# A hybrid SSD and Hyena layer on eight cores: order of the opening, and of the last weight splits

**Trace summary.** How to read it: one execution, slowest core, us unless ns; L and a number is a source line. 1 busy time by engine, 2 the same in 40 slices (tenths; PEclk the granted TensorE clock), 3 DMA queues, 4 the chain that set the end, 5 groups by cost and what they waited for, 6 DMA issues and landing times.

```text
span 1311.5 us, 14392 instructions; the slowest of 8 cores (1275.2 to 1311.5 us)
## 1 busy us (share of the span) xinstructions
PE 1136.2 (87%) x5324; PEld 864.0 (66%) x5324; DVE 750.1 (57%) x1238; ACT 423.7 (32%) x773; POOL 311.2 (24%) x211
## 2 busy tenths in 40 slices
PE   2355656999999999999799999999999999996797
PEld 0233434888888888888666767767776767765443
DVE  1554404587767747666446657474656656474514
ACT  1333233233324424442332333324333333332100
POOL 0023242010011110100315143242505243342300
PEclk9766677788889999999899999999999999998687
DMA  9900000202121012110101111111101101159100
GB/s 285 308 1 0 0 5 28 65 22 64 48 69 37 21 33 60 26 37 20 42 15 53 37 33 36 48 41 37 52 21 52 37 28 41 43 153 244 35 0 32
DMA packets 40214, 72.57 MB, mean 55 GB/s; under 512 B 2634, under 2 KB 25356, under 8 KB 38992
## 3 DMA queue, kind: packets, MB, share of 16 engines
q1 hardware_dynamic: 39124, 70.67, 18.3%
q10 hardware_dynamic: 1020, 0.98, 0.3%
HBM read 68.75 MB, written 2.89 MB: 55 GB/s over the span
## 4 chain that ended last, share of the span: by engine, by line
PE 71%; DVE 14%; POOL 5%; ACT 5%; issue 3%; DMA 1%; ACTq 0%; DVEq 0%; POOLq 0%
PE banks L140 43%; PE banks L1036 5%; PE banks L1115 3%; PE banks L780 3%; PE banks L808 2%; PE banks L1047 2%; POOL buffer L611 2%; PE banks L756 2%; POOL buffer L645 2%; DVE buffer L1646 2%; DMA buffer<-in_filt_b 1%; PE banks L799 1%; PE banks L1135 1%; PE banks L840 1%; PE banks L732 1%
## 5 line engine op out<-in xcount | busy, mean ns | idle before, releaser
L140 PE MATMUL banks<-buffer,buffer 128*128 128x512 f32 (+1 forms) x3024 | 684.3, 384 | 44.7 <-POOL buffer L611 44.7
L140 PEld LDWEIGHTS banks<-buffer,buffer 128*128 128x128 f32 x3024 | 541.5, 196 | 159.4 <-POOL buffer L611 52.6
L611 POOL TENSOR_TENSOR buffer<-buffer,buffer 128x1024 fp32r<-128x1024 f32 x52 | 128.0, 2462 | 671.3 <-ACT buffer L1170 633.5
L1532 DVE SCALAR_TENSOR_TENSOR buffer<-banks,buffer,buffer 128x504 f32<-128x504 f32 (+2 forms) x124 | 86.8, 700 | 322.5 <-ACT buffer L1352 186.2
L1352 ACT ACTIVATE buffer<-banks,buffer 128x512 f32<-128x512 f32 (+1 forms) x72 | 54.3, 754 | 338.0 <-PE banks L140 338.0
L645 POOL TENSOR_TENSOR buffer<-buffer 128x384 f32<-128x384 f32 (+1 forms) x80 | 93.6, 1170 | 106.9 <-DVE buffer L1899 63.1
L1256 ACT ACTIVATE buffer<-banks,buffer 128x512 f32<-128x512 f32 (+1 forms) x52 | 37.8, 727 | 211.6 <-PE banks L140 168.3
L1533 DVE SCALAR_TENSOR_TENSOR buffer<-banks,buffer,buffer 128x504 f32<-128x504 f32 (+2 forms) x124 | 86.9, 701 | 4.4
L1036 PE MATMUL banks<-buffer,buffer 128*128 128x384 f32 x192 | 68.9, 489 | 10.0 <-DVE buffer L1919 10.0
L771 PE MATMUL banks<-buffer,buffer 128*64 128x512 f32 x64 | 30.6, 617 | 48.5 <-ACTq L1242 22.1
L1047 PE MATMUL banks<-buffer,buffer 128*128 128x512 f32 x128 | 61.4, 605 | 0.0
(11 more groups left out here) (187 smaller groups left out, 1290.4 us busy)
## 6 DMA issues: line engine op xcount, KB each, us to landing
buffer<-in_w_in SPq DMA_DIRECT2D x52, 512.0 KB, 4.4
buffer<-in_ada_w SPq DMA_DIRECT2D x8, 1024.0 KB, 19.6
buffer<-in_x_t SPq DMA_DIRECT2D x4, 2048.0 KB, 27.3
buffer<-in_w_out SPq DMA_DIRECT2D x8, 1024.0 KB, 14.2
buffer<-in_filt_w SPq DMA_DIRECT2D x24, 192.0 KB, 2.6
buffer<-in_ada_w SPq DMA_DIRECT2D x8, 512.0 KB, 3.9
buffer<-in_ctx_t SPq DMA_DIRECT2D x1, 1024.0 KB, 20.9
scratch_ys<-buffer SPq DMA_DIRECT2D x8, 128.0 KB, 4.1
```

Source lines behind the costliest of these rows:

```text
L140: ins = pe.matmul(out, w[:, a, k], x[b][:, k, at:at + width], start=(k == 0 and n == 0), stop=(k == KT - 1 and n == 2))
L611: done(pool.tensor_tensor(weights(n)[:, 1], w_raw, weights(n)[:, 0].bitcast(F32), ALU.subtract), "w_split")
L1532: done(dve.scalar_tensor_tensor(a[:, :, 1:row], b[:, :, 0:row - 1], c[:, 0:1], a[:, :, 1:row], ALU.mult, ALU.add), "tap_mid")
```

**Timings so far.**

| what | before |
|---|---|
| time, median of 3 runs | 1312.07 us (1311.99 to 1328.78) |
| the profiled execution's own time | 1313.26 us |
| its span, slowest of 8 cores | 1311.5 us |
| spans of the cores | 1275.2 to 1311.5 us |
| PE busy | 1136.2 us (87%) |
| DVE, ACT, POOL busy | 750.1, 423.7, 311.2 us |
| chain of waits, by engine | PE 71%, DVE 14%, POOL 5%, ACT 5%, issue 3%, DMA 1% |

**Task.**

```python
def rmsnorm(u, w):
    return u * rsqrt(mean(u * u, axis=-1) + EPS) * w

shift_x, scale_x, gate_x = split(silu(c) @ ada_w + ada_b, 3)       # modulation
shift_c, scale_c, gate_c = split(silu(c_ctx) @ ada_w + ada_b, 3)
p_x = (rmsnorm(x, norm_w) * (1 + scale_x) + shift_x) @ w_in        # 2048 tokens
p_c = (rmsnorm(ctx, norm_w) * (1 + scale_c) + shift_c) @ w_in      # 256 tokens
# filter network: three layers of sin(freq * (h @ w + b)), then w4 and a window
y_sx = ssd_mixer(conv(p_x), dt, states of p_c)                     # chunked scan, both directions
y_hx = x0 * bidir_fft_conv(x1 * v, filters)                        # Hyena part of p_x
x = x + gate_x * (concat(rmsnorm(y_sx * silu(z_s)), rmsnorm(y_hx * silu(z_h))) @ w_out)
return rmsnorm(x, final_norm_w)
```

**Patch.** In the opening the small tables of the filter network, the first two token quarters and the constants are loaded ahead of the modulation matrix, all by SyncE's queue. The first two quarters' squares stand between the network's layers, and they are normalised on GpSimd in all 8 tiles. `FUSED` and `PLAIN` become tables by quarter. The four squares of a quarter are added once in place of three times, and TensorE sums the three buffers that are left (for the context, both buffers, with no addition). The statistics of a quarter are taken two quarters ahead, with `spread` in the middle of `project_first`. In the last Hyena tile the weight tile X0 is loaded and split one step earlier, ZH is split before `complex_parts(KT - 1, 1)`, and the second half of `w_out` is loaded after the last weight tile.

```diff
-        FUSED = (1, 5, 7, 3, 4)
-        PLAIN = [k for k in K_ORDER if k not in FUSED]
+        PLAIN = {q: K_ORDER if q < 2 else (0, 2, 6) for q in range(QUARTERS)} | {CTX_Q: range(KT)}
+        FUSED = {q: [k for k in K_ORDER if k not in PLAIN[q]] for q in range(QUARTERS)}
...
-        BY_DVE = FIRST[0:2]
+        BY_DVE, BY_POOL = (0, 1), (2, 3)
...
-            for k in range(5):
-                load_ada(k)
+            sp.dma_start(c_pack, t["c_pack"]).then_inc(S["c_in"], 16)
+            for dst, name in ((feats, "k_feats"), (w1, "filt_w1"), (fb, "filt_b"), (w23, "filt_w23")):
+                sp.dma_start(dst, t[name]).then_inc(S["net_in"], 16)
             load_x(0)
-            for k in range(5, KT):
+            sp.dma_start(consts, t["k_consts"]).then_inc(S["consts_in"], 16)
+            load_x(1)
+            for k in range(KT):
                 load_ada(k)
...
+                    next_weights(n + 2)
                     wait_product(sp, (ct, V, 0))
-                    load_w_out(0)
-                    next_weights(n + 2)
+                    load_w_out(0, 0)
...
             next_weights(n)
+            for piece in range(4):
+                load_w_out(1, piece)
...
-                for n in range(1, squares_in(q)):
-                    pool.wait_ge(S["sq_done"], SQ_BEFORE[q] + n + 1)
-                    done(pool.tensor_tensor(stat_buffer(q, 0), stat_buffer(q, 0), stat_buffer(q, n), ALU.add), "added_pool")
+                pool.wait_ge(S["sq_done"], SQ_BEFORE[q] + 2)
+                done(pool.tensor_tensor(stat_buffer(q, 0), stat_buffer(q, 0), stat_buffer(q, 1), ALU.add), "added_pool")
...
-            take_roots(FIRST[0])
+            for q in FIRST[0:2]:
+                take_roots(q)
+                normalise(q)
...
             complex_parts(KT - 1, 0)
+            split(W_AT[(KT - 1, ZH)])
             complex_parts(KT - 1, 1)
-            split(W_AT[(KT - 1, ZH)])
...
             net_layer(0)
+            pe.wait_ge(S["p_step"], 2)
+            square_sums(0)
+            net_layer(1)
+            pe.wait_ge(S["consts_in"], 32)
+            spread(0)
+            square_sums(1)
             pe.wait_ge(S["silu_c"], 1)
-            modulation(0)
-            modulation(1)
-            net_layer(1)
-            modulation(2)
-            modulation(3)
+            for k in range(2):
+                modulation(k)
+            spread(1)
             net_layer(2)
-            modulation(4)
...
+            for k in range(2, KT):
                 modulation(k)
-            pe.wait_ge(S["consts_in"], 32)
-            spread(FIRST[0])
             columns()
+            pe.wait_ge(S["w_split"], 1)
+            project_dt(0)
+            square_sums(2)
+            project_first(0, lambda: spread(2))
+            project_dt(1)
+            square_sums(CTX_Q)
+            project_first(1, lambda: spread(CTX_Q))
+            project_dt(2)
+            square_sums(3)
+            project_first(2, lambda: spread(3))
+            project_dt(CTX_Q)
+            project((0, CTX_Q))
+            project_dt(3)
+            project_first(3)
...
+            net_layer(0)
+            for n in range(4):
+                square(0, n)
+            net_sines(0)
+            net_layer(1)
+            keep_means(0)
+            for n in range(4):
+                square(1, n)
+            net_sines(1)
+            keep_roots(0)
+            keep_means(1)
+            net_layer(2)
+            keep_roots(1)
+            net_sines(2)
...
-                split_behind(ct + 1, X1)
+                split_behind(*((ct + 1, X1) if ct + 1 < KT else (ct, X0)))
```

More of the change, by code:

```diff
@@ L375, in normed_by, with scaled_by, shifted_by @@
         def normed_by(q, k):
-            earlier = FIRST[:FIRST.index(q)]
-            return sum(KT if n == CTX_Q else len(PLAIN) for n in earlier) + (k if q == CTX_Q else PLAIN.index(k)) + 1
+            return sum(len(PLAIN[n]) for n in FIRST[:FIRST.index(q)]) + list(PLAIN[q]).index(k) + 1
+        def scaled_by(q, k):
+            return sum(len(FUSED[n]) for n in range(q)) + FUSED[q].index(k) + 1
+        def shifted_by(q, k):
+            return sum(len(PLAIN[n]) for n in range(q)) + list(PLAIN[q]).index(k) + 1
         def width_of(job):
@@ L418, in program @@
         SQ_BEFORE = {q: sum(squares_in(n) for n in FIRST[:FIRST.index(q)]) for q in FIRST}
-        BY_DVE = FIRST[0:2]
-        ADDS_BEFORE = {q: sum(squares_in(n) - 1 for n in FIRST[:FIRST.index(q)] if (n in BY_DVE) == (q in BY_DVE)) for q in FIRST}
+        BY_DVE, BY_POOL = (0, 1), (2, 3)
         def stat_buffer(q, n):
@@ L425, in stat_buffer, with summed_buffers, wait_added @@
             return stat[(i, i + 1, i + 2, i + 1)[n] % 3]
-        def wait_adds(eng, q, n):
-            after(eng, S["added_dve" if q in BY_DVE else "added_pool"], ADDS_BEFORE[q] + n)
+        def summed_buffers(q):
+            return [stat_buffer(q, n) for n in ((0, 2, 3) if q < QUARTERS else (0, 1))]
+        def wait_added(eng, q):
+            eng.wait_ge(S["added_dve" if q in BY_DVE else "added_pool"], (BY_DVE if q in BY_DVE else BY_POOL).index(q) + 1)
         def stat_columns(q):
@@ L504, in _ @@
             load_weights(0)
-            for q in FIRST[1:]:
+            for q in FIRST[2:]:
                 load_x(q)
@@ L546, in store_yh, with load_w_out @@
                 sp.dma_start(t["yh"][ct], yh).then_inc(S["yh_out"], 16)
-            def load_w_out(piece):
+            def load_w_out(half, piece):
                 cols = slice(piece * OWN, (piece + 1) * OWN)
-                for half in range(2):
-                    sp.dma_start(w_out[half][:, :, cols], t["w_out"][:, half * KT:(half + 1) * KT, cols]).then_inc(w_out_in[half], 16)
+                sp.dma_start(w_out[half][:, :, cols], t["w_out"][:, half * KT:(half + 1) * KT, cols]).then_inc(w_out_in[half], 16)
             load_w4(0, 1)
@@ L573, in _ @@
                 else:
+                    next_weights(n + 2)
                     wait_product(sp, (ct, V, 0))
-                    load_w_out(0)
-                    next_weights(n + 2)
+                    load_w_out(0, 0)
                     wait_product(sp, (ct, V, 1))
-                    load_w_out(1)
-                    load_w_out(2)
+                    load_w_out(0, 1)
+                    load_w_out(0, 2)
                     wait_product(sp, (ct, V, 2))
@@ L582, in _ @@
                     sp.dma_start(ys_own, t["ys"].rearrange("c p n -> p c n")).then_inc(S["ys_in"], 16)
-                    load_w_out(3)
+                    load_w_out(0, 3)
                     n += 3
             next_weights(n)
+            for piece in range(4):
+                load_w_out(1, piece)
             wait_product(sp, (KT - 1, V, 3))
@@ L626, in normalise @@
                 pool.wait_ge(S["rstd_kept"], FIRST.index(q) + 1)
-                for k in range(KT) if q == CTX_Q else PLAIN:
+                for k in PLAIN[q]:
                     now = tokens_of(q)[:, k]
                     pool.tensor_tensor(now, now, rstd[:, at:at + width], ALU.mult).then_inc(S["x_normed"], 1)
-            take_roots(FIRST[0])
+            for q in FIRST[0:2]:
+                take_roots(q)
+                normalise(q)
             pool.wait_ge(S["dt_hi"], 1)
             done(pool.tensor_tensor(w_dt[:, :, W2:2 * W2], w_dt_raw, w_dt[:, :, 0:W2].bitcast(F32), ALU.subtract), "dt_split")
-            normalise(FIRST[0])
             split(0)
-            for q in FIRST[1:]:
-                if q not in BY_DVE:
+            for q in FIRST[2:]:
+                if q in BY_POOL:
                     add_squares(q)
@@ L724, in square_sums @@
             def square_sums(q):
-                wait_adds(pe, q, squares_in(q) - 1)
+                if q < QUARTERS:
+                    wait_added(pe, q)
+                pe.wait_ge(S["sq_done"], SQ_BEFORE[q] + squares_in(q))
                 at, end = stat_columns(q)
                 width = span(q)[1]
-                src = stat_buffer(q, 0).rearrange("p (s n) -> p s n", n=width)
+                sources = [(buf, s) for buf in summed_buffers(q) for s in range(2 * BANK // width)]
                 for c in range(end - at):
-                    for s in range(2 * BANK // width):
-                        ins = pe.matmul(sums_ps[:, at + c:at + c + 1], src[:, s, c * P:(c + 1) * P], ones, start=(s == 0), stop=(s == 2 * BANK // width - 1))
+                    for n, (buf, s) in enumerate(sources):
+                        src = buf[:, s * width + c * P:s * width + (c + 1) * P]
+                        ins = pe.matmul(sums_ps[:, at + c:at + c + 1], src, ones, start=(n == 0), stop=(n == len(sources) - 1))
                 ins.then_inc(S["stat_mm"], 1)
@@ L749, in take, with project_first @@
                 return bank(job)
-            def project_first(q):
+            def project_first(q, between=None):
                 out = take((0, q))
                 for i, k in enumerate(K_ORDER):
+                    if between is not None and i == KT // 2:
```

(82 more changed lines are left out.)

**After the run.** Faster: a run takes 4.3% less time than it did.

The changed kernel is faster: 0.9566 of the time before, 95% interval 0.9525 to 0.9607, about 57 us. Its executions took 1303.43, 1253.83, 1324.66 and 1256.35 us; the profile is of the second, with a span of 1252.0 us. The ratio compares the fastest executions of each kernel, 1253.83 and 1256.35 us with 1311.99 and 1312.07 us. The forecast was 1228 us, 1206 to 1254 us.

A forecast was written before the change was run, and what follows sets the result against it. TensorE was taken to set the pace from 222 us to the end, mostly waiting before that. The opening's 73 us and the end's 13 us off 1312 us gave 1226 us; predicted 1228 us, range 1206 to 1254 us.

The forecast's parts named there:

- the 86 us counted up for opening and end: Whole kernel: the opening was to gain 73 us and the end 13 us, taken off 1312 us.
- The network starts near 8 us: Opening: with its small tables first in the queue, the filter network starts near 8 us, 15 us sooner.
- The first scaling near 52 us, 24 us sooner: Opening: first token tile scaled near 52 us in place of 76.44 us, by earlier tables and squares moved off the last sine.
- its 73 us: Opening, up to TensorE's steady work from 222 us: the total gain claimed for it was 73 us.
- some back: Opening: the matrix landing last, its six late products and squares between the layers give back part of the gain; no separate size.
- The longer square sums keep part of the waiting: Opening: longer square sums, ScalarE's order and the second weight tile's wait keep what remains of 54.6 us after 43 us go.
- The first quarter's passes, 6 us less: Opening: the first quarter comes already normalised, two VectorE passes a tile, saving about 6 us of the 17 us up to 94.
- 43 us of the 54.6 us of waiting go: Opening, 94 to 222 us: statistics two quarters ahead take 43 us of TensorE's 54.6 us of waiting.
- VectorE and GpSimd collide: Denser opening: they collide and, with a low clock, only the earlier start is kept, about 1290 us; within 2%, chance 0.04.
- the unlikely case: Strongest way to the other side: low clock and engine collision leave only the earlier start, about 1290 us; within 2%, 0.04.
- The clock stays low by elapsed time, whatever the work: Opening: granted clock, 0.60 to 0.70 from 94 to 209 us, stays low by elapsed time; about 1290 us, chance 0.04.
- 13 us at the end: End: of TensorE's 18.7 us waiting for the two last weight splits, 13 us go; the 4.19 us wait goes entirely.

**Why the prediction was too low.**

**What the outcome is made of.** The kernel became 57 us faster (ratio 0.9566, 0.9525 to 0.9607), to 1255 us, against 84 us forecast, and lies just past the upper edge of the range. Between cores with a mean granted clock of 0.93 or more it is 40 us: 29 us by the opening (with that alone changed: 1248.6 us against 1277.9 us) and 10 us by the end (with that alone: 1267.9 us). The other 17 us are clock. In the profile before, six cores ran at 0.81 from about 240 to 395 us and again from 1230 us; in the profile after two cores did, until about 330 us. No run ties this to an edit, and the forecast had no such term: that the time came so near to the range is luck, since of the 86 us counted up for opening and end 40 came. What moved the time is that TensorE no longer waits for each quarter's statistics one after the other: between the square sum that follows the first quarter's first passes and the first product against a whole split weight tile, 54.6 us of waiting in 128 us became 16.8 us in 94 us. This is read from the two traces; no run separates the earlier loads from the statistics taken two quarters ahead.

**The network starts near 8 us: right.** It started at 8.93 us in place of 23.16 us.

**The first scaling near 52 us, 24 us sooner: wrong, and this is the step that failed.** It came at 85.0 us, 8.6 us later than before; 33 of the 41 us that the opening fell short of its 73 us in this core are here. The two gains that the step names did come: the start, 14.2 us, and the squares gone from behind the last sine (19.4 us from there to the first scaling before, 4.1 us after). They would have made it 46.9 us, so a forecast of 52 us leaves 5 us for what is put between the network's layers, which the step called "some back" and took from no row. It was 38.1 us: in the slowest core of each profile, 72.0 us passed from the network's first product to its last sine, and not 33.9 us.

Of these 38.1 us, 12.5 us came ahead of the second layer's products, where a sum of squares of 48 products stands, 10.37 us long where the one before took 3.55 us for 16. Another 18.3 us came ahead of the third layer's, where the second such sum stands with 3.6 us of modulation products and a spread of 2.1 us. The last 7.3 us came in the third layer, where VectorE's nine steps took 11.78 us and not 4.29 us beside eight multiplications on GpSimd.

With one buffer of squares summed in place of three the first scaling came 5.8 us sooner (medians of the eight cores) and the opening ended 24.8 us sooner. The two sums had shrunk by 13.6 us, but in one core a spread then waited 5.5 us for a root that stood behind GpSimd's multiplications. With three of eight tiles of the second quarter on GpSimd in place of all eight, the first scaling came 4.9 us and the end of the opening 5.9 us sooner. No run takes the modulation products out.

**The longer square sums keep part of the waiting, and have no price of their own: named and mis-sized.** They cost busy time of TensorE, and not only waiting. One addition less is 1.24 us less for VectorE and 16 more products of one column for TensorE, 216 ns each. The one-column result makes no such product cheap: each comes with a load of 128 columns of squares as weights, and the loads alone fill 10.32 us of the sum's 10.37 us. By the Trainium skill, page "TensorE: Matmul & The Clock Gate", section "LDWEIGHTS (loading the stationary operand)", a weight load costs by its columns, and not by its rows. The trace agrees as to the columns: loads of 32, 64 and 128 columns took 142, 199 and 302 ns in the mean in the first 170 us of the kernel before, at a clock that changed. With the three additions put back, the statistics whole, the opening ended 14 us sooner and the cores at 0.93 or more 13.6 us sooner: this part of the change cost time.

**The first quarter's passes, 6 us less: right.** From the first scaling to the next square sum it took 11.4 us against 18.0 us.

**43 us of the 54.6 us of waiting go: about right in its cause, high in its size.** From that square sum to the first product against a whole weight tile it took 93.8 us against 128.1 us, 34 us less. The waiting fell by 38 us, and the three longer sums in the stretch took back part of it.

**VectorE and GpSimd collide: seen, and put on the wrong side of the sum.** It stood in the unlikely case alone. By the Trainium skill, page "SBUF — State Buffer", section "SBUF: two separate sides", the two share one pair of ports, held by one of them for a whole instruction, where VectorE reads two inputs from SBUF and GpSimd reads it too. The trace agrees, and shows both slowed: VectorE's nine steps of two inputs each took 11.78 us in place of 4.29 us, and GpSimd's eight multiplications 12.01 us in place of 9.84 us.

**The clock stays low by elapsed time, whatever the work: not borne out.** In cores outside the 0.81 stretches the granted clock was at 1.00 from 225 and 245 us in the kernel before, and from 190 to 215 us in the changed one, read in windows of 5 us (two of the latter dipped once more at 240 us). It came up some 30 us sooner, as the dense products did. It was not at once full: four of these six cores ran the first 20 us of dense products of the changed kernel at 0.50 to 1.00.

**13 us at the end: near.** The waits for the two last weight splits fell from 18.7 us to 8.1 us, and the end alone was worth 10 us. The second split did go ahead of one pair of additions, but still behind the other, 4.4 us of GpSimd.

Still open: whether the change has any part in how often cores run at 0.81. Both kernels had such cores in the first series and in the last, and the kernel before had them in the series between.

**What to carry to other kernels.**

Price every operation that a reordering puts between the links of a chain, from its own row, before counting what the earlier start gains: the network began 14 us sooner and ended 24 us later. An addition saved on one engine may be paid several times over on another; here VectorE's 1.24 us stood against TensorE's 3.4 us, on the path. And before a gain is put down to an edit, compare the granted clock of the cores: one profile held cores of 1311.5 and 1275.2 us with the same program.

**What the runs showed of the hardware.**

- The square sums ran at two speeds. 48 products took 10.23 us at a granted clock of 0.50, 32 took 3.63 us at 1.00: 213 against 113 ns each. These two windows of the changed kernel hold them:

```profile
119.00:123.00 4.00, 4.00 (x34) 3.58 (x32) 3.52 (x7) 0.63 (x1) 0.00 (x0) 1.00 0.01 4
...
145.00:155.00 10.00, 10.00 (x48) 9.90 (x47) 0.00 (x0) 0.00 (x0) 0.00 (x0) 0.50 0.00 0
```

- Ahead of about 60 us the clock row and the durations disagree: 48 products of the same kind took 10.37 us with the row at 1.00. No run here tells why.

```profile
22.00:33.00 11.00, 10.45 (x49) 10.48 (x50) 0.00 (x0) 1.65 (x4) 0.00 (x0) 1.00 1.00 343
```

- Under steady products some cores were held at 0.81 for 150 us while others, with the same work at the same time, ran at 1.00. Two of each kind were on the same die, and all were back at 1.00 by 395 us with TensorE busy throughout.
- VectorE's nine steps of the network (128x384, two inputs) took 4.29 us alone, 6.45 us with three of GpSimd's multiplications (128x512) beside them, and 11.78 us with eight.
